# Head products of a chunk in one block, projection steps in another

### What is the reference?

```python
def step(S, inp):
    r_t, d_t, k_t, v_t, kk_t, b_t = inp
    sa = jnp.einsum('bhvk,bhk->bhv', S, -kk_t)
    S = S * d_t[:, :, None, :] + sa[..., None] * b_t[:, :, None, :] + v_t[..., None] * k_t[:, :, None, :]
    return S, jnp.einsum('bhvk,bhk->bhv', S, r_t)
```

### Which lines change?

The state sum and the output sum get a PSUM bank for each pair, so that they can stay open while other products run. The part of the state sum that needs only K and V, and the parts of the output sum that need the old state and V, are issued before Z and U are read. All head products of a chunk stand in one block, and the twelve projection steps follow in one block. VectorE copies the output in two instructions, and its and ScalarE's steps that free the projection banks are spread anew over the chunks; in VectorE's list they come after the samples' work and the convolution's taps, but for one in the third chunk.

```diff
-RKV_DONE = [[i for i in range(6) if 12 * c < 8 * i + 8 <= 12 * c + 12] for c in range(4)]
+RKV_DONE = [[0], [1], [2, 3], [4, 5]]
...
         ZP, B = ps[0:2], ps[2:8]
+        SB_, OB = (B[4][:, 0:CH], B[1][:, 0:CH]), (B[3][:, 0:CH], B[5][:, 0:CH])
...
-                pe.wait_ge(S['tr_free'], 8 * g + 4)
+                pe.wait_ge(S['tr_free'], 8 * g + 6)
                 pe.wait_ge(S['zero_ready'], g + 2)
                 for c in range(NCH):
                     n = NCH * g + c
                     state = S_st[c % 2]
+
+                    def out_part(p):
+
+                        if c:
+                            pe.wait_ge(S['o_ready'], 2 * n - 1 + p)
+                        heads(OB[p], state[:, p, :], AR[:, NCH * p + c, 1, :], True, False)
+                        heads(OB[p], V_st[:, NCH * p + c, :], X2[:, NCH * p + c, 1, :], False, False)
+
                     if c:
                         pe.wait_ge(S['s_ready'], n)
                     for p in range(2):
...
                         heads(B[0][:, CH * p:CH * p + CH], AR[:, u, 0, :], state[:, p, :], True, False)
                         ins = heads(B[0][:, CH * p:CH * p + CH], X2[:, u, 0, :], V_st[:, u, :], False, True)
                     note(ins, 'zq_mm')
-                    rkv_of_next(g, 4 * c)
-                    pe.wait_ge(S['zq_ready'], n + 1)
+                    for p in range(2):
+                        heads(SB_[p], KTok_st[:, NCH * p + c, :], V_st[:, NCH * p + c, :], True, False)
                     if c == 0:
                         pe.wait_ge(S['tt_ready'], 6 * g + 6)
+                    out_part(0)
+                    pe.wait_ge(S['zq_ready'], n + 1)
                     for p in range(2):
                         ins = heads(B[2][:, CH * p:CH * p + CH], TT_st[:, NCH * p + c, :], Z_st[:, p, :])
                     note(ins, 'u_mm')
-                    rkv_of_next(g, 4 * c + 1)
+                    out_part(1)
                     pe.wait_ge(S['ust_ready'], n + 1)
                     for p in range(2):
-                        u = NCH * p + c
-                        d = B[0][:, 128 + CH * p:128 + CH * p + CH]
-                        heads(d, BT_st[:, u, :], U_st[:, p, :], True, False)
-                        ins = heads(d, KTok_st[:, u, :], V_st[:, u, :], False, True)
+                        ins = heads(SB_[p], BT_st[:, NCH * p + c, :], U_st[:, p, :], False, True)
                     note(ins, 's_mm')
-                    rkv_of_next(g, 4 * c + 2)
-                    pe.wait_ge(S['o_ready'], n) if c else pe.wait_ge(S['tr_free'], 8 * g + 6)
                     for p in range(2):
-                        u = NCH * p + c
-                        o = B[3][:, CH * p:CH * p + CH]
-                        heads(o, state[:, p, :], AR[:, u, 1, :], True, False)
-                        heads(o, U_st[:, p, :], X1[:, u, 1, :], False, False)
-                        ins = heads(o, V_st[:, u, :], X2[:, u, 1, :], False, True)
+                        ins = heads(OB[p], U_st[:, p, :], X1[:, NCH * p + c, 1, :], False, True)
                     note(ins, 'o_mm')
-                    rkv_of_next(g, 4 * c + 3)
+                    for step in range(4 * c, 4 * c + 4):
+                        rkv_of_next(g, step)
...
                     dve.wait_ge(S['o_mm'], n + 1)
-                    link(v.tensor_copy(O[:, :, CH * c:CH * c + CH], B[3][:, 0:128].rearrange("p (a n) -> p a n", a=2)),
-                         'o_ready')
-                    if g + 1 < NG:
-                        if c == 0 and g == 0:
-                            dve.wait_ge(S['lora_ready'], 3)
-                        for i in RKV_DONE[c]:
-                            shifted_rkv(g + 1, i)
+                    for p in range(2):
+                        note(v.tensor_copy(O[:, p, CH * c:CH * c + CH], OB[p]), 'o_ready')
+                    if c == 2 and g + 1 < NG:
+                        shifted_rkv(g + 1, RKV_DONE[2][0])
                     if c == 1:
                         sample_part(1)
                         sample_part(2)
                     elif c != 3:
                         sample_part((0, None, 3)[c])
                     some_taps((2, 1, 4, 3)[c])
+                    if g + 1 < NG:
+                        if c == 0 and g == 0:
+                            dve.wait_ge(S['lora_ready'], 3)
+                        for i in RKV_DONE[c][c == 2:]:
+                            shifted_rkv(g + 1, i)
```

More of the change, by code:

```diff
@@ L1515, in _ @@
                 note(ins, 'tr_mm')
-                pe.wait_ge(S['o_ready'], NCH * (g + 1))
+                pe.wait_ge(S['o_ready'], 2 * NCH * (g + 1))
                 pe.wait_ge(S['tr_free'], 8 * (g + 1))
@@ L1725, in _ @@
                 b = from_ring()
-                act.wait_ge(S['o_ready'], NCH * (g + 1))
+                act.wait_ge(S['o_ready'], 2 * NCH * (g + 1))
                 note(fn(O[:, :, NP + 1:NCOL:2], b[:, 0:2 * NS].rearrange("p (a s) -> p a s", a=2), ACT.Copy), 'tr_free')
@@ L1964, in _ @@
                                                      scalar=PP[:, p, c, CH:CH + 1],
-                                                     in1=B[0][:, 128 + CH * p:128 + CH * p + CH], op0=M, op1=AD)
+                                                     in1=SB_[p], op0=M, op1=AD)
                     note(ins, 's_ready')
                     dve.wait_ge(S['o_mm'], n + 1)
-                    link(v.tensor_copy(O[:, :, CH * c:CH * c + CH], B[3][:, 0:128].rearrange("p (a n) -> p a n", a=2)),
-                         'o_ready')
-                    if g + 1 < NG:
-                        if c == 0 and g == 0:
-                            dve.wait_ge(S['lora_ready'], 3)
-                        for i in RKV_DONE[c]:
-                            shifted_rkv(g + 1, i)
+                    for p in range(2):
+                        note(v.tensor_copy(O[:, p, CH * c:CH * c + CH], OB[p]), 'o_ready')
+                    if c == 2 and g + 1 < NG:
+                        shifted_rkv(g + 1, RKV_DONE[2][0])
                     if c == 1:
```

### Where does the old version spend its time?

The page is one execution under the profiler, slowest core; times in us unless marked ns, Lnnn a source line. Parts: engine busy times, 40 slices in busy tenths (PEclk is TensorE's granted clock), DMA queues, the critical chain, the costliest instruction groups (busy, mean ns, idle before and its releaser), DMA issues. The chain is left out here.

```text
span 1106.8 us, 17738 instructions
## 1 busy us (share of the span) xinstructions
PE 967.0 (87%) x7221; PEld 564.4 (51%) x7221; DVE 531.6 (48%) x1014; ACT 230.3 (21%) x476; POOL 347.4 (31%) x396
## 2 busy tenths in 40 slices
PE   5999999999999978788998798897987878789896
PEld 4878777877877775356333333333333323323231
DVE  2158759766875868745621111111112335424685
ACT  3241134115113411430211111111111111111012
POOL 0059609914970892001011101101013213312330
PEclk9999999999999998889999998988989888989999
DMA  8535244234524192395699999999999999999931
GB/s 236 188 118 183 97 131 168 108 125 131 189 85 154 45 330 73 155 359 187 239 394 418 418 417 412 412 404 405 401 403 400 401 375 379 401 415 402 387 98 41
DMA packets 98972, 295.65 MB, mean 267 GB/s; under 512 B 19603, under 2 KB 50901, under 8 KB 82232
## 3 DMA queue, kind: packets, MB, share of 16 engines
q1 hardware_dynamic: 80695, 254.02, 60.1%
q0 software_dynamic: 18192, 40.46, 9.8%
HBM read 284.12 MB, written 36.30 MB: 290 GB/s over the span
## 5 line engine op out<-in xcount | busy, mean ns | idle before, releaser
L1278 PE MATMUL bank<-big 64*64 64x64 f32 (+7 forms) x6778 | 910.9, 367 | 117.1 <-DMA big<-in_w_up 70.5
L1278 PEld LDWEIGHTS bank<-big 64*64 64x64 f32 (+3 forms) x6778 | 516.7, 152 | 462.1 <-issue 378.6
L1577 ACT ACTIVATE big<-bank 128x512 f32<-128x512 f32 (+6 forms) x283 | 121.2, 450 | 714.6 <-PE bank L1278 396.9
L1075 POOL DMA_INDIRECT big<-xg,big x32 | 32.3, 1008 | 404.2 <-PE bank L561 353.3
L919 DVE TENSOR_TENSOR big<-big,bank 128x256 f32<-128x256 f32 x32 | 13.4, 420 | 239.3 <-ACT big L1577 239.3
L2069 POOL TENSOR_SCALAR big<-big 128x256 f32<-128x256 f32 x120 | 124.5, 1038 | 1.7
L2081 POOL TENSOR_TENSOR big<-big 128x256 f32<-128x256 f32 x120 | 86.2, 718 | 0.3
L1867 DVE SCALAR_TENSOR_TENSOR big<-big 128x256 f32<-128x256 f32 x120 | 78.7, 656 | 4.1
L979 DVE SCALAR_TENSOR_TENSOR big<-big 128x1024 f32<-128x1024 f32 (+1 forms) x48 | 61.4, 1280 | 17.3 <-DMA big<-yrows,big 14.1
L1092 POOL DMA_INDIRECT big<-yrows,big x48 | 51.2, 1067 | 51.0 <-DVE big L979 28.4
L1577 ACT ACTIVATE big<-big 128x272 f32<-128x272 f32 (+8 forms) x104 | 48.2, 509 | 46.7 <-DVE big L814 12.3
(11 more groups left out here) (163 smaller groups left out, 406.5 us busy)
## 6 DMA issues: line engine op xcount, KB each, us to landing
big<-in_w_gate SPq DMA_DIRECT2D x64, 1024.0 KB, 15.8
big<-in_w_up SPq DMA_DIRECT2D x64, 1024.0 KB, 20.4
big<-in_w_down SPq DMA_DIRECT2D x64, 1024.0 KB
big<-in_w_in SPq DMA_DIRECT2D x29, 1024.0 KB, 5.3
yrows<-big POOLq DMA_DIRECT2D x32, 512.0 KB, 3.5
big<-in_w_out SPq DMA_DIRECT2D x2, 2048.0 KB, 16.2
big<-in_state_wkv SPq DMA_DIRECT2D x32, 64.0 KB, 2.2
out_wkv_s<-big SPq DMA_DIRECT2D x32, 64.0 KB, 3.8
```

Of the source, the lines that this page charges most:

```text
L1075: pool.indirect_dma_start(out=x[0:n, :], out_offset=None, in_=xg, in_offset=bass.IndirectOffsetOnAxis(ap=idxu[0:n, col:col + 1], axis=0), ...
L1278: return nc.tensor.matmul(out_, lhsT=lhsT, rhs=rhs, start=start, stop=stop)
L1577: return nc.scalar.activation(out_, in_, f, **kw)
```

### What were the times without the change?

| | |
|---|---|
| median of three runs | 1104.72 us (1104.01 to 1107.85) |
| span of the profiled execution | 1106.8 us |
| TensorE matmul busy (PE) | 967.0 us, 87% |
| TensorE weight loads (PEld) | 564.4 us, 51% |
| VectorE busy (DVE) | 531.6 us, 48% |
| GpSimd busy (POOL) | 347.4 us, 31% |
| ScalarE busy (ACT) | 230.3 us, 21% |
| mean granted TensorE clock | 0.939 |

### Faster or slower?

Run time went down by 0.75%.

The kernel after takes 1097.41 us (median of five runs, 1096.99 to 1100.17), beside 1105.1 us for the kernel before in the same comparison: ratio 0.9925, 95% interval 0.9904 to 0.9945, which is 6.1 to 10.6 us less than 1105.1. The forecast was 1094 us.

What follows compares the result with a forecast made beforehand. TensorE was taken to bound the first three groups' chunk stage; 1.08 us saved on switches less 0.14 us for open copies nets 0.94 us per chunk, about 11 us over twelve chunks: 1094 us, between 1090 and 1100.

Steps and rivals of the forecast that it cites:

- That a switch costs 0.36 us, and belongs to the switch: Chunks of first three head groups: each change between head products and projections costs 0.36 us; three fewer save 1.08 us per chunk.
- the prediction's way to slower: Same chunks: 0.36 us belongs to every semaphore wait, nothing saved, both round trips open, about 1113 us; slower had chance 0.04.
- That an open round trip costs 0.37 us: At the two ScalarE copies per chunk: 0.37 us each unfilled; with products filling them, about 0.14 us added per chunk.
- That every chunk gains alike: Chunk stage of first three head groups: net 0.94 us saved per chunk, about 11 us over twelve chunks.
- That the last group gives nothing: Last head group: no projections, TensorE waits for VectorE's list, 1.70 us at one place; no gain counted.
- That VectorE's later releases might hold TensorE: After the chunk stages: the gain should reach the end unless VectorE's later releases of projection banks make TensorE wait; no size given.

### Why was the prediction right, and by which errors?

**The main cause.** The kernel is 7.7 us faster by the medians (interval 6.1 to 10.6 us) because a chunk of the first three head groups switches once instead of four times between head products (64-row matmuls) and projections (128-row matmuls), at 0.36 us a switch, which is 1.08 us per chunk, and pays back about half of it (0.51 us) in two waits for ScalarE that projections used to cover. Net a chunk fell from 8.76 to 8.22 us, and the three stages by 5.8 us. The last group, which has no projections, gave 3.6 us more in the profiled executions, mostly because VectorE waited less there for work behind the convolution's sums (3.9 us in all before, 0.6 after).

**That a switch costs 0.36 us, and belongs to the switch: right.** The prediction took 0.36 us, a gap in TensorE's weight loads, for the price of a switch, and saved three switches a chunk. With the early products and the separate banks, but projections left in four places, the stage stayed at 34.39 us (34.40 before), and the gap stood before products that wait for no semaphore, too. With one block of projections and the sums and banks of before, a chunk took 8.92 us; had the 0.36 us belonged to each semaphore wait, which was the prediction's way to slower, it would have been 9.5. With the whole change and no wait for the copies it took 7.73 us, against 1.84 for sixteen paired products, 5.48 for twelve steps and 0.36 for one switch, 7.68 in all. The Trainium skill, TensorEngine Tiling (Array Packing), Key Properties, says that changing the tiling mode drains TensorE, as distinct from changing the tile within a mode. The trace agrees for one direction: the gap of 0.36 us stands where projections give way to head products, and none stands between products that differ only in their half. Where head products give way to projections, the weight loads run on without a gap.

**That an open round trip costs 0.37 us: the step that failed.** The prediction took TensorE's idle time in front of a product that waits for ScalarE, and counted the products that now stand in the trip against it. The trip measures 0.60 us: in the kernel before with its projections moved into one block, nothing fills it, and the copy of U started 0.82 us behind the copy of Z, of which 0.23 us are the two paired products between them; the state update started 1.06 us behind the copy of U, of which 0.46 us are products. TensorE showed 0.38 us idle at the same two places; its rows cover the remaining 0.2 us. The Trainium skill, Perfetto Trace Analysis, Tensor Engine Instruction, says that a matmul's recorded end is an estimate and that the write's acknowledgement and the semaphore come behind it. The trace agrees: the two products of U were recorded as ending at 319.03 + 0.45 = 319.48 us, and the copy that waited for them started at 319.52. The larger part of what the idle time misses lies inside the records: these eight show 0.45 us of busy time, where a stream of as many takes 0.23.

So the filling hides less than was thought. The first trip has four paired products (0.46 us) in it and leaves 0.60 - 0.46 = 0.14 us open, the second has two (0.23 us) and leaves 0.37. That is 0.51 us a chunk; the prediction had 0.14. Taking both waits away shortened the chunk by 0.49 us, from 8.22 to 7.73. With the right trip the sum is 8.76 - 1.08 + 0.51 = 8.19 us, and 8.22 was measured. The figure was in the trace of before: in its last group, where only the two products of U are in between, the two copies start 0.85 us apart; less 0.23, that is 0.62.

```profile
410.89 0.28 ACT L1577 ACTIVATE big<-bank 128x128 f32<-128x128 f32 x1 [1.02 <-PE bank L1278]
...
411.74 0.28 ACT L1577 ACTIVATE big<-bank 128x128 f32<-128x128 f32 x1 [0.58 <-PE bank L1278]
```

**That every chunk gains alike: nearly.** The prediction took the same gain twelve times. After the change the first chunk of a stage takes 8.40 us. There the second copy comes 1.01 us behind the first, because the early output product stands behind the wait for VectorE's last step of the triangular inverse (the matrix that turns Z into U), which that product does not need. That is 0.18 us, three times. The weight loads behind that wait, and the second copy:

```profile
304.59 0.78 PEld L1279 LDWEIGHTS bank<-big 64*64 64x64 f32 x24 [0.23 <-DVE big L1935]
...
305.32 0.28 ACT L1580 ACTIVATE big<-bank 128x128 f32<-128x128 f32 x1 [0.73 <-PE bank L1279]
```

**That the last group gives nothing: wrong.** The prediction saw that TensorE waits there for VectorE's list, but did not ask what VectorE waits for. In the kernel before it waited 0.81 and 1.09 us for output products that stood behind convolution sums in TensorE's queue, and 1.98 us at the end for sums that ran in a stretch with a granted clock of 0.80; after, 0, 0 and 0.60 us, the last with a clock of 1.00. With the sums of the last group alone moved behind the head products, the group took 29.58 us instead of 32.09, and 28.51 in the whole change. That the place of the sums keeps the clock up is not shown: with the whole change and the two copy waits taken out as well, the sums stood in the same place and VectorE's list was as short, but the clock at the end was 0.80 again and the group took 30.08 us. So in these single executions about 1.6 of the 3.6 us go with the clock, and what decides when it falls stays open.

**That VectorE's later releases might hold TensorE: they did not.** The prediction named this as what could keep the gain from the end. After the change a chunk's projection block and first products still take 320.93 - 314.36 = 6.57 us from state update to next copy: the sum of 0.23 (output), 5.48 (steps), 0.36 (switch) and 0.46 us (products of Z) is 6.53.

So the time fell into the range with two errors that partly cancel: about 5 us too much in the first three groups (11 forecast, 5.8 measured), 3.6 us too little in the last. That they cancel is luck.

### What carries over to other kernels?

Price a switch between matmuls of different row heights by the gap in the weight loads, and count switches before counting products; but what stood between the products also covered round trips, and those must be put into the same sum. Take a round trip from the start of one copy to the start of the next, less the products in between, not from TensorE's idle time, which showed 0.38 of the 0.60 us here. And where one engine waits for another's list, read that list's own waits before calling the stage closed.

### What did the runs show that was not expected?

A TensorE to ScalarE to TensorE round trip that moves 128x128 numbers takes 0.60 us here; the copy itself shows 0.28 us, and TensorE's idleness 0.38.

TensorE's granted clock was at half (0.50, the 1.2 GHz level) in parts of the last group, though the slices in the page of the profile show 0.8 or 0.9. Stretches of two to four microseconds show it twice in the kernel before, and in the kernel after only in the first of the two places. Before:

```profile
418.00:422.00 4.00, 2.30 (x44) 1.69 (x42) 3.86 (x8) 0.00 (x0) 3.92 (x5) 1.00 0.15 56
...
424.00:428.00 4.00, 3.74 (x30) 2.68 (x32) 3.82 (x6) 0.21 (x1) 0.00 (x0) 0.50 0.02 4
428.00:432.00 4.00, 3.62 (x57) 2.93 (x56) 2.88 (x4) 0.56 (x2) 0.00 (x0) 0.77 0.00 0
...
434.40:437.00 2.60, 1.41 (x6) 0.87 (x6) 2.38 (x8) 1.00 (x3) 0.00 (x0) 0.93 0.74 142
437.00:439.00 2.00, 1.83 (x4) 1.49 (x5) 1.66 (x5) 0.28 (x2) 0.00 (x0) 0.50 0.45 93
```

After:

```profile
420.00:424.00 4.00, 2.18 (x40) 2.18 (x42) 3.93 (x8) 0.28 (x1) 1.10 (x1) 0.64 0.00 0
424.00:428.00 4.00, 4.00 (x39) 2.81 (x38) 3.79 (x12) 0.28 (x1) 0.00 (x0) 0.51 0.23 39
428.00:430.00 2.00, 1.63 (x15) 1.29 (x14) 1.84 (x6) 1.05 (x3) 0.00 (x0) 1.00 0.77 146
```

Before, the first fall follows a stretch in which TensorE was busy 2.30 of 4 us, waiting for VectorE, and the second one in which it was busy 1.41 of 2.60 us. The second fall covered the sums that VectorE waited 1.98 us for; in the kernel after those sums ran at the upper level. In the kernel without the two copy waits the second fall was there again (0.80 over the last 8.61 us).
